# Expert blocks in expert order with gate and up weights loaded once, and down products in plain float32

## The chip, the cores and the metric

The program runs on one core of one Trainium2 chip. The metric is the device time in microseconds of one execution. Three executions of the kernel before took 2405.3 to 2410.84 us, with a median of 2410.56.

## What is computed

A batch of 512 tokens of width 1024 goes through two layers of a first block (three kinds of attention, a dense feed-forward) and one layer of a second block, whose last part is a mixture of 16 experts. Only this last part is touched:

```python
g_prob, g_idx = lax.top_k(softmax(ht @ w_group_router + group_bias), 1)      # one group of 4
e_val, e_loc = lax.top_k(softmax(in_group expert logits), 2)                 # two of its 4 experts
weights = g_prob * e_val / sum(e_val)
a = einsum('td,edf->tef', ht, w_e_gate)      # 1024 -> 256
u = einsum('td,edf->tef', ht, w_e_up)
hid = silu(a) * u * gates
out = hid.reshape(t, 16 * 256) @ w_e_down.reshape(16 * 256, 1024)
```

Each token uses 2 of the 16 experts, so there are 1024 (token, expert) rows. All data are float32. With the reference's inputs the experts get 60, 54, 61, 51, 62, 60, 63, 71, 75, 66, 80, 77, 63, 55, 76 and 50 of them.

## The kernel before

Everything is written engine by engine, with semaphores counted; a stage is a block of five instruction streams (SyncE, ScalarE, VectorE, GpSimd, TensorE) that ends in a barrier of all of them. A float32 product is done as three products of "float32r" operands: each operand is split in a high part, rounded by a ScalarE copy, and a low part, the VectorE difference (`hi*hi + lo*hi + hi*lo`).

`transpose_split` norms and transposes the tokens. Its SP stream calls `ExpertWeights.ahead` (line 2245), which loads gate/up and down weights of experts 0 and 1, in four gate/up loads and two down loads of 1 MB. `route` (line 2252) then loads the router's weights on the same queue (line 2294), makes the router's products, picks the experts, counts tokens by expert on TensorE and works out on VectorE, as one chain in which each operation waits for the last, the slot of each row (lines 2386 to 2408).

The rows stand in blocks of 128 slots. There are always BLOCKS = 23 of them: one for each expert, in the order of the experts, and SPILLS = 7 more, for experts with over 128 rows. Which expert a spill block belongs to is only known on the chip; a spare one takes expert 15. All 23 are computed. GpSimd scatters the rows into `moe_in` in DRAM (line 2464), eight indirect DMAs.

`experts` (line 2411) runs the blocks, with two buffers (b % 2) of everything. For a block b:

- SP loads gate/up (two halves of 1 MB, line 2476) and down weights (1 MB, line 2478) of block b's expert, two blocks ahead. It waits for `gu_lo_done` for each half and for `d_lo_done`, in the order gate/up half 0, half 1, down.
- ScalarE (loop at line 2548) copies y of block b-2 out, casts x of block b+1, casts gate/up half 0 of block b+1, stores y of b-2, casts the turned hidden rows of b-1 (`h_hi`), casts gate/up half 1, casts the down weights of b (`down_hi`) and applies silu (`gate`). It issues the loads of x and the stores of y, 512 KB each.
- VectorE (loop at line 2616) follows with the low parts in the same order (`x_lo`, `w_lo`, `h_lo`, `down_lo`) and with the gate times up product (`gated`).
- TensorE (loop at line 2681) turns x of block b+1 (`x_turn`, 8 transposes), makes the first half of up (`up(b, 0)`, 12 products of 512 columns), turns the hidden rows of b-1 (`h_turn`), makes the second half (`up(b, 1)`, 12 products) and the down product of b-1 (`down`, 12 products, waiting for `ht_lo_done` and `d_lo_done`).

`combine` gathers each token's two rows of `moe_out` and adds them to x. The lines named in the rows: 2510 and 2582 are the two parts of gate/up, 2502 of x, 2518 and 2589 of the hidden rows, 2525 and 2595 of the down weights; 2540 and 2611 copy y out; 2640, 2653, 2664 and 2676 are TensorE's x transposes, up products, hidden transposes and down products. Line 1067 lies in the first block's attention: a product of two float32 operands that are not split, 12 of them in each of two layers.

## Time and profile before

| | us |
|---|---|
| median of three executions | 2410.56 |
| the profiled execution | 2403.36 |
| its span in the trace | 2401.6 |
| TensorE products busy | 2096.2 (87%) |
| VectorE busy | 1252.7 (52%) |
| ScalarE busy | 847.9 (35%) |
| DMA mean over the span | 110 GB/s |

The profile's span runs from the first to the last instruction. Busy shares are averages over the whole program, and the expert stage is its last tenth, so they tell little of it: it has to be read by stretches. Records of products have their ends modelled, and overlap; the distance from one start to the next is what a product costs, its own duration is longer. In the rows PE is TensorE (PEld its weight loads), DVE VectorE, ACT ScalarE, SPq and ACTq the DMA issues of SyncE and ScalarE. `<-` names what ended an idle time.

### The profile page before, as it was taken

Reading aid. Unit: us, or ns where it says so; the run is one execution under the profiler, and the core shown is the slowest. Engines: PE = TensorE matmul, PEld = TensorE weight load, DVE = VectorE, ACT = ScalarE, POOL = GpSimd, SP = SyncE. Lnnn points to the kernel's source line nnn. Section 1 sums busy time; section 2 is a strip of 40 time slices with the busy share of each in tenths; the row PEclk is TensorE's granted clock in tenths of the full one; section 3 lists DMA queues with packets and bytes.
Section 4 is the critical chain, followed back from the end, with each engine's and each line's share of the span. In section 5 each row is a group of like instructions: output and inputs, shape, how many; then the busy total and the mean of one; then the engine's idle time right before and its main releaser. Section 6 shows DMA issues by size and latency. Waiting matters only on the chain. (4 is left out here: it accounts for less than half of the span.)

```text
span 2401.6 us, 30205 instructions
## 1 busy us (share of the span) xinstructions
PE 2096.2 (87%) x11466; PEld 1769.4 (74%) x11466; DVE 1252.7 (52%) x2348; ACT 847.9 (35%) x1381; POOL 500.3 (21%) x342
## 2 busy tenths in 40 slices
PE   6988899799999699798979999988799999459994
PEld 6788677688888588776758888867787878347773
DVE  3676453544443547835454444438952232358895
ACT  3434332422221245333332221214334351147772
POOL 2653320000000136433100000004353334010001
PEclk9999888899999799888879999998899999679997
DMA  3111100512220121110033212106545531269995
GB/s 137 53 54 36 36 1 1 188 71 92 105 105 18 59 71 54 36 36 18 1 124 121 83 75 105 70 8 178 80 123 170 173 105 36 115 256 399 402 412 211
DMA packets 60623, 265.11 MB, mean 110 GB/s; under 512 B 15568, under 2 KB 20304, under 8 KB 36048
## 3 DMA queue, kind: packets, MB, share of 16 engines
q1 hardware_dynamic: 51568, 230.91, 27.7%
q10 hardware_dynamic: 6624, 24.12, 2.6%
q0 software_dynamic: 2304, 8.39, 0.9%
q8 instruction: 80, 1.31, 0.2%
q14 instruction: 47, 0.39, 0.1%
HBM read 240.36 MB, written 35.09 MB: 115 GB/s over the span
## 5 line engine op out<-in xcount | busy, mean ns | idle before, releaser
L415 PE MATMUL ffn_up<-f_hi,ffn_gu_hi 128*128 128x512 f32 x704 | 275.9, 392 | 15.2 <-DVE ffn_gu_lo L386 12.4
L415 PE MATMUL ffn_up<-f_lo,ffn_gu_hi 128*128 128x512 f32 x704 | 275.2, 391 | 0.0
L415 PE MATMUL ffn_up<-f_hi,ffn_gu_lo 128*128 128x512 f32 x704 | 275.0, 391 | 0.0
L1028 PE MATMUL fill_ps<-mix_whi,h_hi 128*128 128x256 f32 (+1 forms) x704 | 214.6, 305 | 15.3 <-DVE mix_wlo L914 8.3
L1028 PE MATMUL fill_ps<-mix_whi,h_lo 128*128 128x256 f32 (+1 forms) x704 | 205.2, 291 | 0.0
L1028 PE MATMUL fill_ps<-mix_wlo,h_hi 128*128 128x256 f32 (+1 forms) x704 | 205.0, 291 | 0.0
L369 DVE TENSOR_TENSOR ffn_silu<-ffn_silu,ffn_up 128x512 f32<-128x512 f32 x44 | 30.3, 688 | 292.9 <-ACT ffn_silu L341 292.9
L415 PEld LDWEIGHTS ffn_up<-f_hi,ffn_gu_hi 128*128 128x128 f32 x704 | 133.1, 189 | 44.0 <-DVE ffn_gu_lo L386 12.9
L1028 PEld LDWEIGHTS fill_ps<-mix_whi,h_hi 128*128 128x128 f32 x704 | 141.7, 201 | 29.3 <-issue 9.2
L381 DVE TENSOR_TENSOR x<-ffn_down,x 128x512 f32<-128x512 f32 x176 | 119.7, 690 | 80.5 <-PE ffn_down L430 79.7
L1485 POOL TENSOR_TENSOR w_lo<-two_raw,w_hi 128x1024 fp32r<-128x1024 f32 x48 | 123.9, 2596 | 168.6 <-ACT w_hi L1568 168.6
L1108 PEld LDWEIGHTS o_ps<-values,prob_t 128*128 128x128 f32 x800 | 119.0, 214 | 54.1 <-DVE prob_t L896 42.5
L1108 PE MATMUL o_ps<-values,prob_t 128*128 128x64 f32 x800 | 123.4, 291 | 38.3 <-DVE prob_t L896 34.8
L616 POOL TENSOR_TENSOR mix_wlo<-mix_raw,mix_whi 128x1024 fp32r<-128x1024 f32 x56 | 141.2, 2531 | 70.0 <-ACT mix_whi L675 60.2
L415 PEld LDWEIGHTS ffn_up<-f_hi,ffn_gu_lo 128*128 128x128 f32 x704 | 133.0, 189 | 28.0
L415 PEld LDWEIGHTS ffn_up<-f_lo,ffn_gu_hi 128*128 128x128 f32 x704 | 133.0, 189 | 27.6
L341 ACT ACTIVATE ffn_silu<-ffn_up 128x512 f32<-128x512 f32 x44 | 26.3, 598 | 343.6 <-PE ffn_up L415 343.6
L1028 PEld LDWEIGHTS fill_ps<-mix_whi,h_lo 128*128 128x128 f32 x704 | 142.0, 202 | 0.6
L1028 PEld LDWEIGHTS fill_ps<-mix_wlo,h_hi 128*128 128x128 f32 x704 | 141.6, 201 | 0.0
L887 DVE CUSTOM_DVE_ANT_0 s_ps<-s_ps,const 128x128 f32<-128x128 f32 (+1 forms) x124 | 58.9, 475 | 156.9 <-issue 156.9
L742 ACT ACTIVATE prob<-s_ps,neg_max 128x128 f32<-128x128 f32 (+3 forms) x160 | 84.5, 528 | 149.8 <-DVE neg_max L887 149.8
L430 PE MATMUL ffn_down<-ffn_d_hi,ffn_hid_hi 128*128 128x512 f32 x352 | 136.9, 389 | 0.0
(422 smaller groups left out, 5166.3 us busy)
## 6 DMA issues: line engine op xcount, KB each, us to landing
moe_raw_gu<-in_w_e_gu SPq DMA_DIRECT2D x46, 1024.0 KB, 11.9
mix_raw<-in_w_mix SPq DMA_DIRECT2D x30, 1024.0 KB, 4.9
two_raw<-in_w_two SPq DMA_DIRECT2D x25, 1024.0 KB, 5.1
moe_raw_d<-in_w_e_down SPq DMA_DIRECT2D x23, 1024.0 KB, 8.4
ffn_raw_gu<-in_w_gate SPq DMA_DIRECT2D x22, 1024.0 KB, 4.9
ffn_raw_gu<-in_w_up SPq DMA_DIRECT2D x22, 1024.0 KB, 6.2
ffn_raw_d<-in_w_down SPq DMA_DIRECT2D x22, 1024.0 KB, 4.8
moe_in<-in_zero SPq DMA_DIRECT2D x23, 512.0 KB, 7.7
```

Of the source, the lines that this page charges most:

```text
L341: nc.scalar.activation(act_t[:, b, :], up_ps[0][b][:], ACT.Silu).then_inc(silu_done, 1)
L369: nc.vector.tensor_tensor(act_t[:, b, :], act_t[:, b, :], up_ps[1][b][:], ALU.mult).then_inc(prod_done, 1)
L381: nc.vector.tensor_tensor(x_nt, down_ps[n % 4][:], x_nt, ALU.add).then_inc(added, 1)
L415: last = nc.tensor.matmul(up_ps[m][b][:], ww[:, m, k, b * P:(b + 1) * P], aw[:, k, :], start=n == 0, stop=n == 3 * KD - 1)
L430: last = nc.tensor.matmul(down_ps[n % 4][:], aw[:, k, t * P:(t + 1) * P], ww[:, k, c * 512:(c + 1) * 512], start=i == 0, stop=i == 3 * HB - 1)
L616: nc.gpsimd.tensor_tensor(w_lo[s][:, cols], w_raw[s][:, cols], w_hi[s][:, cols].bitcast(F32), ALU.subtract).then_inc(lo_done, 1)
L742: nc.scalar.activation(prob[i][:], s_ps[n % 3][:, 0:(i + 1) * P], ACT.Exp, bias=neg_max[:, i:i + 1], scale=-1.0, accum_out=row_sum[a % 2][ ...
L887: nc.vector.tensor_tensor_reduce(out=s, in0=s, in1=bias, scale=-(DIFF_D if DIF0 <= a < DSA0 else HEAD) ** -0.5, scalar=-NEG * 10, op0=ALU. ...
L1028: last = nc.tensor.matmul(b[:, 0:cols], aw[:, k, t * P:(t + 1) * P], ww[:, k, 0:cols], start=k == 0 and n == 0, stop=k == KD - 1 and n == 2)
L1108: last = nc.tensor.matmul(o_ps[:, i * HEAD:(i + 1) * HEAD], prob_t[n % 2][:, b * P:(b + 1) * P], val[:, b, v, :], start=b == 0, stop=b == i)
L1485: nc.gpsimd.tensor_tensor(w_lo[s][:, cols], w_raw[s][:, cols], w_hi[s][:, cols].bitcast(F32), ALU.subtract).then_inc(lo_done, 1)
```

## The change

The blocks stand in the order of the experts: all blocks of expert 0, all of expert 1, and so on; what is spare comes last and takes expert 15. VectorE works out, beside the slots, a plan of 101 integers: for each block the number of experts begun up to it, which of two gate/up buffers it reads and which expert's down weights it needs, and for each expert how many split halves must be done before its buffer is free.

SP loads gate/up once per expert, 16 times, both halves after the last split of the expert two before, and counts up `gu_ready` when an expert's weights are in. ScalarE and VectorE read the block's buffer number from the plan into a register; ScalarE also reads the count to wait for.

Down weights are no longer split. They are loaded from ScalarE's queue into four slots (expert 0's ahead, three more once the scatter is over, then one for each block), with the expert's number read from the plan, and TensorE multiplies them as they are with the hidden rows as they are: 4 float32 products for each block in place of 12. The hidden rows leave PSUM in one ScalarE copy (`h_out`), which now stands after the second gate/up half; the first half (`w_hi(b + 1, 0)`) stands at the head of ScalarE's and VectorE's step. The splits `h_lo`, `down_hi` and `down_lo` are gone. Ahead of the routing five loads are issued, not six. The diff, cut to its core:

```diff
+PLAN_UPTO, PLAN_PLACE, PLAN_DONE, PLAN_HALVES = 0, BLOCKS, 2 * BLOCKS, 2 * BLOCKS + EXPERTS
+PLAN_DOWN = PLAN_HALVES + EXPERTS
+PLAN = PLAN_DOWN + BLOCKS
+DOWN_SLOTS = 4
...
-        self.gu = [core.sb(f"moe_raw_gu{s}", [P, KD, 2 * HID], ctx=ctx) for s in range(2)]
-        self.down = [core.sb(f"moe_raw_d{s}", [P, HB, D], ctx=ctx) for s in range(2)]
+        self.gu = core.sb("moe_raw_gu", [P, 2, KD, 2 * HID], ctx=ctx)
+        self.down = core.sb("moe_raw_d", [P, DOWN_SLOTS, HB, D], ctx=ctx)
         self.gu_in = [[core.sem(f"moe_gu_in{s}{h}", ctx) for h in range(2)] for s in range(2)]
-        self.down_in = [core.sem(f"moe_d_in{s}", ctx) for s in range(2)]
+        self.down_in = [core.sem(f"moe_d_in{s}", ctx) for s in range(DOWN_SLOTS)]
...
     def ahead(self, sp):
         for s in range(2):
             for h in range(2):
                 self.load_gu(sp, s, s, h)
-            self.load_down(sp, s, s)
-def route(core, w, hi, lo, share, slot, spill_of):
+        self.load_down(sp, 0, 0)
...
+                tt(first, upto, more, ALU.subtract)
+                base = more
+                link(nc.vector.scalar_tensor_tensor(base, first, 1.0 * P, const[:, C_OWN:C_OWN + EXPERTS], ALU.mult, ALU.add))
+                own = place[:, 0]
+                tt(own, before_ps[:].rearrange("p (t e) -> p t e", t=TB), bcast(base.unsqueeze(1), [P, TB, EXPERTS]), ALU.add)
...
+                expert = const[0:1, C_EXPERT:C_EXPERT + EXPERTS]
+                tt(first[0:1], first[0:1], expert, ALU.add)
+                tt(upto[0:1], upto[0:1], expert, ALU.add)
+                shape = [1, BLOCKS, EXPERTS]
+                tt(grid_f[:], bcast(first[0:1].unsqueeze(1), shape), bcast(const[0:1, C_COUNT:C_COUNT + BLOCKS].unsqueeze(2), shape), ALU.is_le)
+                link(nc.vector.tensor_reduce(plan_f[:, PLAN_UPTO:PLAN_UPTO + BLOCKS], grid_f[:], AX, ALU.add))
+                link(nc.vector.tensor_scalar(plan_f[:, PLAN_DOWN:PLAN_DOWN + BLOCKS], plan_f[:, PLAN_UPTO:PLAN_UPTO + BLOCKS],
+                                             -1.0, None, ALU.add))
+                tt(grid_f[:], grid_f[:], bcast(const[0:1, C_SIGN:C_SIGN + EXPERTS].unsqueeze(1), shape), ALU.mult)
+                link(nc.vector.tensor_reduce(plan_f[:, PLAN_PLACE:PLAN_PLACE + BLOCKS], grid_f[:], AX, ALU.add))
+                link(nc.vector.tensor_scalar(plan_f[:, PLAN_PLACE:PLAN_PLACE + BLOCKS], plan_f[:, PLAN_PLACE:PLAN_PLACE + BLOCKS],
+                                             -1.0, 1.0, ALU.mult, ALU.add))
+                link(nc.vector.tensor_scalar(plan_f[:, PLAN_DONE:PLAN_DONE + EXPERTS], upto[0:1], 1.0, 1.0, ALU.mult, ALU.add))
+                link(nc.vector.tensor_scalar(plan_f[:, PLAN_HALVES:PLAN_HALVES + EXPERTS], upto[0:1], 2.0, 2.0, ALU.mult, ALU.add))
+                link(nc.vector.tensor_copy(plan[:], plan_f[:]))
...
+        def place_of(engine, b):
+            n = PLAN_PLACE + b
+            return engine.value_load(plan[0:1, n:n + 1], min_val=0, max_val=1)
+        def upto_of(engine, b):
+            n = PLAN_UPTO + b
+            return engine.value_load(plan[0:1, n:n + 1], min_val=1, max_val=EXPERTS)
+        def raw_gu(place, h):
+            return w_moe.gu[:, bass.ds(place, 1), h * HK:(h + 1) * HK, :].rearrange("p s k n -> p (s k) n")
...
-                spills = [sp.value_load(spill_of[0:1, j:j + 1], min_val=0, max_val=EXPERTS - 1) for j in range(SPILLS)]
-                for b in range(2, BLOCKS):
-                    s = b % 2
-                    e = b if b < EXPERTS else spills[b - EXPERTS]
+                def gu_there(e):
                     for h in range(2):
-                        sp.wait_ge(gu_lo_done, 2 * (b - 2) + h + 1)
-                        w_moe.load_gu(sp, e, s, h)
-                    sp.wait_ge(d_lo_done, b - 1)
-                    w_moe.load_down(sp, e, s)
+                        sp.wait_ge(gu_in[e % 2][h], 16 * (e // 2 + 1))
+                    sp.sem_inc(gu_ready, 1)
+                for e in range(EXPERTS):
+                    if e >= 2:
+                        n = PLAN_HALVES + e - 2
+                        gu_used = sp.value_load(plan[0:1, n:n + 1], min_val=2, max_val=2 * BLOCKS)
+                    if e >= 2:
+                        gu_there(e - 1)
+                        sp.wait_ge(gu_lo_done, gu_used)
+                        for h in range(2):
+                            w_moe.load_gu(sp, e, e % 2, h)
+                    if e == 0:
+                        gu_there(0)
+                gu_there(EXPERTS - 1)
...
+                def load_down(b):
+                    n = PLAN_DOWN + b
+                    w_moe.load_down(act, act.value_load(plan[0:1, n:n + 1], min_val=0, max_val=EXPERTS - 1), b % DOWN_SLOTS)
...
-                    act.wait_ge(gu_in[s][h], 16 * (b // 2 + 1))
+                    if h == 0:
+                        place[b] = place_of(act, b)
+                        act.wait_ge(gu_ready, upto_of(act, b))
                     if b >= 2:
                         act.wait_ge(up_sum, b - 1)
                     nc.scalar.copy(gu_hi[s][:, h * HK:(h + 1) * HK, :],
-                                   w_moe.gu[s][:, h * HK:(h + 1) * HK, :]).then_inc(gu_hi_done, 1)
-                def h_hi(b):
+                                   raw_gu(place[b], h)).then_inc(gu_hi_done, 1)
+                def h_out(b):
                     s = b % 2
                     act.wait_ge(h_turned, b + 1)
                     if b >= 2:
                         act.wait_ge(down_sum, 2 * (b - 1))
-                    nc.scalar.copy(ht_hi[s][:], ht_ps[:].rearrange("p (k n) -> p k n", k=HB)).then_inc(ht_hi_done, 1)
-                def down_hi(b):
-                    s = b % 2
-                    act.wait_ge(d_in[s], 16 * (b // 2 + 1))
-                    if b >= 2:
-                        act.wait_ge(down_sum, 2 * (b - 1))
-                    nc.scalar.copy(d_hi[s][:], w_moe.down[s][:]).then_inc(d_hi_done, 1)
+                    nc.scalar.copy(ht[s][:], ht_ps[:].rearrange("p (k n) -> p k n", k=HB)).then_inc(ht_done, 1)
...
+                for b in range(1, DOWN_SLOTS):
+                    load_down(b)
                 x_hi(0)
                 for b in range(BLOCKS):
+                    if b + 1 < BLOCKS:
+                        w_hi(b + 1, 0)
                     if b >= 2:
                         y_half(b - 2)
                     if b + 1 < BLOCKS:
                         x_hi(b + 1)
-                        w_hi(b + 1, 0)
                     if b >= 2:
                         store_y(b - 2)
-                    if b >= 1:
-                        h_hi(b - 1)
+                    if b >= 2 and b - 2 + DOWN_SLOTS < BLOCKS:
+                        act.wait_ge(down_sum, 2 * (b - 1))
+                        load_down(b - 2 + DOWN_SLOTS)
                     if b + 1 < BLOCKS:
                         w_hi(b + 1, 1)
-                    down_hi(b)
+                    if b >= 1:
+                        h_out(b - 1)
                     gate(b)
...
+                    if b + 1 < BLOCKS:
+                        w_lo(b + 1, 0)
                     if b >= 2:
                         y_half(b - 2)
                     if b + 1 < BLOCKS:
                         x_lo(b + 1)
-                        w_lo(b + 1, 0)
-                    if b >= 1:
-                        h_lo(b - 1)
-                    if b + 1 < BLOCKS:
                         w_lo(b + 1, 1)
-                    down_lo(b)
                     gated(b)
                 y_half(BLOCKS - 2)
-                h_lo(BLOCKS - 1)
...
-                    pe.wait_ge(ht_lo_done, b + 1)
-                    pe.wait_ge(d_lo_done, b + 1)
+                    pe.wait_ge(ht_done, b + 1)
+                    pe.wait_ge(d_in[b % DOWN_SLOTS], 16 * (b // DOWN_SLOTS + 1))
                     for c in range(2):
                         if b >= 1:
                             pe.wait_ge((y_act, y_dve)[c], b)
                         for k in range(HB):
-                            for n, (aw, ww) in enumerate(((ht_hi, d_hi), (ht_lo, d_hi), (ht_hi, d_lo))):
-                                last = nc.tensor.matmul(down_ps[c][:], aw[s][:, k, :], ww[s][:, k, c * HD:(c + 1) * HD],
-                                                        start=k == 0 and n == 0, stop=k == HB - 1 and n == 2)
+                            last = nc.tensor.matmul(down_ps[c][:], ht[s][:, k, :], w_moe.down[:, b % DOWN_SLOTS, k, c * HD:(c + 1) * HD], start=k == 0, stop=k == HB - 1)
                         last.then_inc(down_sum, 1)
```

## Rows read from the trace of the kernel before

**Rows 1.** Busy table 2155 to 2350: us, PE, PEld, DVE, ACT, POOL; clock, DMA share, GB/s.

```profile
2155.00:2350.00 195.00, 181.84 (x869) 144.78 (x868) 174.71 (x152) 144.82 (x151) 0.00 (x0) 1.00 1.01 403
```

**Rows 2.** Waits, 2145 to 2355 us: us in total, times, longest.

```profile
ACT moe_gu_hi L2510 <- DMA moe_raw_gu<-in_w_e_gu: 18.1, 32, 1.6
PE moe_down_ps L2676 <- DVE moe_ht_lo L2589: 14.1, 21, 1.9
...
SPq L2243 <- DVE moe_d_lo L2595: 176.8, 20, 10.9
```

**Rows 3.** Timeline of TensorE, one block's step: start us, us, what.

```profile
2346.67 1.03 PE L2640 MATMUL moe_xt_ps<-const,moe_rows 128*128 128x128 f32 x8
2347.46 0.48 PE L2653 MATMUL moe_up_ps<-moe_gu_hi,moe_xt_hi 128*128 128x512 f32 x1
...
2350.30 0.38 PE L2664 MATMUL moe_ht_ps<-const,moe_hid 128*128 128x128 f32 x2
2350.43 0.48 PE L2653 MATMUL moe_up_ps<-moe_gu_hi,moe_xt_hi 128*128 128x512 f32 x1
...
2353.06 0.39 PE L2653 MATMUL moe_up_ps<-moe_gu_lo,moe_xt_hi 128*128 128x512 f32 x1
2353.87 0.50 PE L2676 MATMUL moe_down_ps<-moe_d_hi,moe_ht_hi 128*128 128x512 f32 x1 [0.42 <-DVE moe_ht_lo L2589]
...
2356.73 0.39 PE L2653 MATMUL moe_up_ps<-moe_gu_hi,moe_xt_hi 128*128 128x512 f32 x1
```

**Rows 4.** Timeline of TensorE, first and last hidden rows turned.

```profile
2143.68 0.44 PE L2664 MATMUL moe_ht_ps<-const,moe_hid 128*128 128x128 f32 x2 [0.42 <-DVE moe_hid L2603]
...
2365.15 0.38 PE L2664 MATMUL moe_ht_ps<-const,moe_hid 128*128 128x128 f32 x2
```

**Rows 5.** Line 1067, plain float32: instructions (ns min/median/max), then timeline of weight loads.

```profile
L1067 PE MATMUL s_ps<-mix_out x48: 376/587/1006, 72.1 to 891.1; 64*128 64x256 f32 x16, 64*128 64x384 f32 x16, 64*128 64x512 f32 x16
...
889.26 0.19 PEld L1067 LDWEIGHTS s_ps<-mix_out 64*128 64x128 f32 x1 [0.24 <-issue]
889.69 0.19 PEld L1067 LDWEIGHTS s_ps<-mix_out 64*128 64x128 f32 x1 [0.24 <-issue]
```

**Rows 6.** Groups by line, 2145 to 2350: busy us, mean ns | idle before.

```profile
L2582 DVE TENSOR_TENSOR moe_gu_lo<-moe_raw_gu,moe_gu_hi 128x2048 fp32r<-128x2048 f32 x40 | 91.6, 2291 | 21.1 <-ACT moe_gu_hi L2510 20.6
L2510 ACT CAST moe_gu_hi<-moe_raw_gu 128x2048 fp32r<-128x2048 f32 x40 | 76.4, 1911 | 18.0 <-DMA moe_raw_gu<-in_w_e_gu 17.8
...
L2502 ACT CAST moe_xt_hi<-moe_xt_ps 128x512 fp32r<-128x512 f32 x40 | 21.5, 591 | 34.0 <-PE moe_xt_ps L2640 34.0
...
L2540 ACT COPY moe_rows<-moe_down_ps 128x512 f32<-128x512 f32 x20 | 11.6, 578 | 0.6 <-PE moe_down_ps L2676 0.6
L2589 DVE TENSOR_TENSOR moe_ht_lo<-moe_ht_ps,moe_ht_hi 128x256 fp32r<-128x256 f32 x20 | 8.3, 418 | 0.0
...
L2518 ACT CAST moe_ht_hi<-moe_ht_ps 128x256 fp32r<-128x256 f32 x19 | 6.9, 365 | 0.0
```

**Rows 7.** Line 2470 on SP, register loads: ns min/median/max, first and last start.

```profile
L2470 SPq TENSOR_LOAD <-moe_spill_of x7: 261/278/542, 2102.5 to 2106.6; - x7
```

**Rows 8.** Line 2492, y stores: ns min/median/max of the issue on ScalarE's queue.

```profile
L2492 ACTq DMA_DIRECT2D moe_out<-moe_rows x23: 326/326/363, 2152.8 to 2371.3; - x23
```

**Rows 9.** DMA issues, 2145 to 2350: count, size, median us to landing.

```profile
moe_raw_gu<-in_w_e_gu SPq DMA_DIRECT2D x38, 1024.0 KB, 12.1
```

**Rows 10.** Timeline of VectorE at the end of the routing.

```profile
2099.19 0.17 DVE L2393 SCALAR_TENSOR_TENSOR route_extra<-route_extra,const 128x16 f32<-128x16 f32 x1
2099.39 0.22 DVE L2397 SCALAR_TENSOR_TENSOR route_place<-route_before_ps,route_extra 128x64 f32<-128x64 f32 x1
...
2101.22 0.26 DVE L2336 TENSOR_TENSOR route_spill_f<-route_extra,const 1x112 f32<-1x112 f32 x1
```

**Rows 11.** DMA issues of the whole span: size, us from issue to landing.

```profile
route_raw<-in_w_route SPq DMA_DIRECT2D x1, 80.0 KB, 4.0
...
feature<-in_feature SPq DMA_DIRECT2D x1, 12.0 KB, 2.4
```

More of the change, by code:

```diff
@@ L2248, in ahead, with route @@
                 self.load_gu(sp, s, s, h)
-            self.load_down(sp, s, s)
-def route(core, w, hi, lo, share, slot, spill_of):
+        self.load_down(sp, 0, 0)
+def route(core, w, hi, lo, share, slot, plan):
     nc = core.nc
@@ L2386, in _ @@
                 dve.wait_ge(counted, 1)
-                more, upto, spill = (extra[:, n] for n in range(3))
+                more, upto, first = (extra[:, n] for n in range(3))
                 link(nc.vector.tensor_scalar(more, count_ps[:], 1.0 * P, None, ALU.is_gt))
@@ L2422, in experts @@
         gu_lo = [core.sb(f"moe_gu_lo{s}", [P, KD, 2 * HID], F32R, ctx=st) for s in range(2)]
-        d_hi = [core.sb(f"moe_d_hi{s}", [P, HB, D], F32R, ctx=st) for s in range(2)]
-        d_lo = [core.sb(f"moe_d_lo{s}", [P, HB, D], F32R, ctx=st) for s in range(2)]
         xt_hi = [core.sb(f"moe_xt_hi{s}", [P, KD, P], F32R, ctx=st) for s in range(2)]
@@ L2428, in experts @@
         hid = [core.sb(f"moe_hid{s}", [P, HID], ctx=st) for s in range(2)]
-        ht_hi = [core.sb(f"moe_ht_hi{s}", [P, HB, P], F32R, ctx=st) for s in range(2)]
-        ht_lo = [core.sb(f"moe_ht_lo{s}", [P, HB, P], F32R, ctx=st) for s in range(2)]
+        ht = [core.sb(f"moe_ht{s}", [P, HB, P], ctx=st) for s in range(2)]
         y = [rows[:, s, :] for s in range(2)]
@@ L2449, in experts @@
         h_turned = core.sem("moe_h_turned", st)
-        ht_hi_done = core.sem("moe_ht_hi_done", st)
-        ht_lo_done = core.sem("moe_ht_lo_done", st)
+        ht_done = core.sem("moe_ht_done", st)
         down_sum = core.sem("moe_down_sum", st)
@@ L2769, in second_block @@
                                 rows=(rows, gain_row, w["ffn_gain2"].partition_broadcast(P)))
-                route(core, w, hi, lo, share, slot, spill_of)
-            experts(core, w_moe, rows, slot, spill_of)
+                route(core, w, hi, lo, share, slot, plan)
+            experts(core, w_moe, rows, slot, plan)
             combine(core, share, slot, out)
```

59 lines of the change are left out of this document (21 added, 38 removed).

## The prediction

> **What bounds the kernel now.** Of the 2401.6 us only the expert stage, its routing and the first loads are touched, so I read that stretch alone. First the busy-time table over its steady part [rows 1]: in 195 us TensorE is busy for 182, VectorE for 175, ScalarE for 145, the DMA engines are full (share 1.01, 403 GB/s), and the granted clock is 1.00 (the 2.4 GHz level). Nothing is slack by much, so the question is which of three nearly full resources sets the pace and which is next. Then the table of waits [rows 2]: TensorE waits 14.1 us for the low half of the turned hidden rows, ScalarE 18.1 us for gate/up weights, and the SP queue stands 176.8 us in front of its down load until VectorE has split the previous one; the next gate/up loads queue behind that. So loads are late, the splits are late behind them, and TensorE loses a little in each block.
>
> The pace: the first block's hidden rows are turned at 2143.68 and the last block's at 2365.15 [rows 4], 221.5 us for 22 steps. Of these 20 are whole; one lacks the turning of a next block's x, one is half an up product and a down product. TensorE's own work in a step [rows 3]: x turned 0.79 (2346.67 to 2347.46), first half of up 2.84 (to 2350.30), hidden turned 0.13, second half 2.86 (last start 2353.06 and one spacing of 0.23), wait, down 2.86 (2353.87 to 2356.73). That is 9.48 us. 20 x 9.48 + 8.69 + 5.72 = 204.0, so 17.5 us of the 221.5 are waits. More than that can't be won while TensorE does this work.
>
> **Down products in plain float32.** Each block had 12 products of 512 columns, 0.23 us apart; now it has 4. The nearest plain float32 product in this trace is the indexer's (line 1067, both operands float32): 24 products in the program give 48 records [rows 5], so one product is two records, and weight loads of 512-column records stand 0.43 us apart (889.26, 889.69) at full clock. 0.427 is two passes of 512 columns at 2.4 GHz, where a product of the split form takes one (0.213) and some. 4 x 2 x 0.427 + 0.1 for the first record (0.50 for 0.39 in [rows 3]) is 3.52 us, against 2.86: +0.66 a block. Bounds: as two one-pass records 8 x 0.23 + 0.1 = 1.94 (-0.92); with a start-up in every record 8 x 0.53 = 4.2 (+1.4). I take 0.43: that row is the same kind of product over the same number of columns, and only its 64 rows for 128 differ. TensorE's step becomes 10.14 us.
>
> **The splits of the down weights and of the hidden rows** go. VectorE loses 2.29 (the down split has the shape of a gate/up half) and 0.42 of a step, ScalarE 1.91 [rows 6]. VectorE was busy 0.90 of the stretch in [rows 1], 9.2 of 10.3 us; with 6.5 left it is no bound. The hidden rows now leave PSUM in one ScalarE copy, but it is queued behind the second gate/up half. With t = 0 at the end of an up product (durations in [rows 6]): gate done 0.5 (as long as the hidden copy, and a handover); two register loads; first half 1.91; y half 0.58; the x casts, which need x turned at 3.52 + 1.03 = 4.55; y store, down load; second half 1.91; hidden copy 0.37. Seven register loads on SP start between 2102.5 and 2106.6, 0.68 us apart [rows 7]; none on ScalarE or VectorE is in the trace. Bounds: 0 (hidden behind the running copy) and 0.94 (the longest load, 0.54 for 0.28, each time); I take 0.67. A DMA issue is 0.33 [rows 8]. The copy ends at 0.5 + 1.3 + 1.9 + 0.6 = 4.3, casts to 5.8 with the x load's issue, 7.1, 9.0, 9.4. Down can start at 10.14, so there is 0.7 us of cover; without it each late us delays TensorE by about half of that or more.
>
> **Gate/up loaded once per expert.** The experts get 50 to 80 tokens each with these inputs (from the reference), so none fills a second block: blocks 0 to 15 are experts 0 to 15 as before, and the 7 spare blocks all take expert 15. So 7 x 2.10 = 14.7 MB of gate/up loads go, all at the end. In blocks 2 to 15 a step still moves 2.10 + 1.05 + 0.52 + 0.52 = 4.19 MB. At 403 GB/s that is 10.4 us, at the pace measured (221.5 less the short ends, 10.3) a little less: DMA and TensorE are level there, and in the last blocks DMA needs only 5.2 us and TensorE alone decides. What relieves the earlier ones: three down loads go out beside the first block, where the queues are not full, and down loads no longer stand in front of gate/up in SP's queue. What burdens them: both halves are now requested only after the second half's VectorE split, and both must be there before ScalarE takes the first. From that request (t = 9.4 - 0.4 + 2.3 = 11.3) to the need two steps on (20.28 + 1.8 = 22.1) there are 10.8 us, plus the 0.7 of cover. Loads now land 12.1 us after issue (median) [rows 9], with the previous expert's and a down load ahead in their queue; with 1.05 MB (2.6 us) out of that queue I take 9.5, so it fits.
>
> The steps then sum to 20 x 10.14 + 9.35 + 6.38 = 218.5, against 221.5: **-2.9 us**. If DMA paces the 12 steps of the early experts at 10.4, it is +0.2 instead.
>
> **Routing.** On VectorE's chain, which ends before the barrier that releases the scatter, a 16-element operation takes 0.20 us from start to start, a 112-element one 0.26 and the same gap of 0.03, 0.29 [rows 10]: about 0.19 and 1 ns an element. Removed: two of 64 (0.52) and three for the spills (0.8). Added: four of 368 elements (0.56 each, 2.24) and seven small ones up to 101 (1.6). Net +2.5 us, all on the path, since ScalarE, TensorE and GpSimd stand at that barrier. In return one 1 MB load less stands ahead of the router weights. Their load landed 4.0 us after issue; a 12 KB load with nothing ahead took 2.4 [rows 11], TensorE waits for it through two splits, and 1 MB is 2.5 us at this rate: -1.4 (bounds -1.6 and 0). Net **+1.1**.
>
> **Start and end of the stage.** The scatter shares the DMA with the third expert's load, requested some 2 us later now; total bytes are the same, so 0, bounds -1.5 and +1.4. The first block's hidden rows no longer wait behind a down split: the 0.42 us in [rows 4] goes, **-0.4**. The last block: down +0.66, no low half (0.42 and a handover) before it, **+0.2**. The three early down loads cost ScalarE about 3 us while it waits for the first x; cover enough.
>
> **Sum:** -2.9 + 1.1 - 0.4 + 0.2 = -2.0 us. The profiled execution took 2403.36 us (span 2401.6) and would take 2401.4. The median of the three runs is 2410.56, 7.2 above it, so the forecast for the median is 2408.5.
>
> The Trainium skill, in "DMA: Bandwidth & Descriptors", section Specifications, states an HBM limit of about 358 GB/s for a core. The trace moves 403 over 195 us [rows 1], so here the measurement decides. By that limit 4.19 MB would take 11.7 us, the kernel before could not run at 10.3 a step, and the sum would be about +18; rival D is its mechanism, priced from this case's rate.
>
> **Rivals.**
> A. Late weights (slower). One mechanism: ScalarE stands at the head of its step for the whole expert's gate/up load, and y, x and hidden copies queue behind it. The loop is landing time L + 9.5 us of ScalarE and VectorE work (1.8 to 11.3) over two steps. L of 12.1 as today gives 10.8 a step, 0.66 lost in 12 steps, +8 and a sum of +6; from L = 12.4 it is slower by 0.3%. I price it at L = 13.3: 1.25 lost, +15, the sum +13: 2423.5. For: L reaches past 12 today, requests go out later. Against: the queue is shorter, DMA is relieved first.
> B. Register loads drain ScalarE (slower). Three a step; at 1.5 us its own work is 6.3 (2 x 1.91, 2 x 0.59, 0.58, and 0.37 twice) + 4.5 + 1.0 for three DMA issues = 11.8 a step, over all 21: +35, 2445. Against: the SP rows.
> C. Plain float32 is cheaper than the indexer's row (faster). At 1.94 a down product TensorE needs 8.6; the first experts stay at DMA's 10.3, the 8 load-free steps fall to 9.3: -8, and the sum is -7.5: 2403.
> D. The DMA engines give less beside the new mix of queues. A tenth less, 363 GB/s, makes 13 steps of 11.5: +18, 2426.5. Nothing in the trace points to it.
> E. The weights aren't loaded once. The requests are counted by expert, so I give it nothing.
>
> **How the numbers follow.** Forecast 0.62, A 0.20, B 0.08, D 0.02, C 0.08. The forecast's own ends, from the bounds above, are 2405.5 and 2414. The range goes from C to A, 2402 to 2424, and leaves out B, D and A's far end. The measurement tells 0.3% (7.2 us) from no change: faster 0.08, same 0.62, slower 0.30.
>
> **What would show it.** Right: down records 0.43 us apart, eight a block; from first to last hidden turn 218 to 219 us; TensorE nearly without waits from then on; DMA share near 0.5 in the last seven blocks with no step shorter for it; VectorE's share in the stage down to about 0.7; the routing chain 2.5 us longer, the router load landing in under 3. Wrong: TensorE or ScalarE waiting for the gate/up load (A), gaps on ScalarE before every first half in the spare blocks too (B), a down product of 2 us (C).

## The result, and the profile after

The changed kernel took 2417.03 us (median of 20 runs, 2405.78 to 2423.52), the kernel before 2404.73 (20 runs, 2396.67 to 2410.84) beside it: a ratio of 1.0047, interval [1.0035, 1.0060]. It is slower by half a per cent, beyond the 0.3% that can be told from no change, where the forecast was a tenth of a per cent faster. The time lies inside the range of 2402 to 2424, but by rival A's case and not by the forecast's. The forecast also started from a median of three executions, 2410.56, that lay 5.8 us above the median of twenty: as a difference the change costs 12.3 us where 2.0 us of gain were forecast.

The profiled execution has a span of 2419.8 us, 18.2 more than the one before. Timeline of TensorE after the change: first hidden turn, one step in the spare blocks, last hidden turn (start us, us, what).

```profile
2145.36 0.38 PE L2688 MATMUL moe_ht_ps<-const,moe_hid 128*128 128x128 f32 x2
...
2326.72 0.38 PE L2688 MATMUL moe_ht_ps<-const,moe_hid 128*128 128x128 f32 x2
...
2329.88 3.70 PE L2699 MATMUL moe_down_ps<-moe_raw_d,moe_ht 128*128 128x512 f32 x8
2333.42 1.04 PE L2664 MATMUL moe_xt_ps<-const,moe_rows 128*128 128x128 f32 x8
...
2337.04 0.38 PE L2688 MATMUL moe_ht_ps<-const,moe_hid 128*128 128x128 f32 x2
...
2383.31 0.38 PE L2688 MATMUL moe_ht_ps<-const,moe_hid 128*128 128x128 f32 x2
```

From first to last turn it is now 237.95 us, against 221.5 in [rows 4] and 218.5 forecast. That is 16.5 of the 18.2. The rest (the two executions are level ahead of it: the tokens' transposes before the router start at 2061.97 and 2061.91): the routing's last operation ends at 2102.92 (before: 2101.96, two operations behind the last of [rows 10]), the first x is turned 1.05 us later after that than before, the first block's stretch is 0.3 shorter, and the tail from the last turn to the end is the same 36.5. Busy time by stretch, after: the fourteen steps in which new experts come, then the spare blocks (columns as in [rows 1]).

```profile
2145.40:2304.00 158.60, 144.40 (x579) 96.75 (x578) 96.19 (x85) 82.28 (x98) 0.00 (x0) 0.98 0.91 341
2304.00:2383.00 79.00, 78.81 (x319) 53.68 (x318) 45.30 (x42) 41.71 (x51) 0.00 (x0) 1.00 0.47 167
```

The two stretches are two different machines. In the second TensorE is busy all the time, DMA at half: six whole steps of 10.02 to 10.38 us, as the forecast had them. In the first TensorE lacks 14 us of 158.6, and the steps between hidden turns run 10.05, 12.11, 10.03, 12.73, 13.88, 10.03, 10.30, 11.16, 10.99, 11.59, 11.56, 10.74, 10.97, 14.80: 11.5 on average. VectorE has fallen from 0.90 in [rows 1] to 0.61 and ScalarE from 0.74 to 0.52. No engine is full, DMA moves 341 GB/s where it moved 403. When everything is below full, a loop of waits sets the pace. Waits in the stage, after (2140 to 2380 us; then SyncE's queue, 2130 to 2380; columns as in [rows 2]):

```profile
DVE moe_gu_lo L2622 <- ACT moe_gu_hi L2548: 86.3, 40, 4.3
ACT moe_gu_hi L2548 <- issue: 46.5, 25, 3.2
...
ACT moe_gu_hi L2548 <- SPq L2495: 27.6, 12, 4.1
...
PE moe_down_ps L2699 <- ACT moe_ht L2556: 14.2, 10, 2.8
...
SPq L2495 <- DMA moe_raw_gu<-in_w_e_gu: 120.9, 13, 12.2
SPq L2244 <- DVE moe_gu_lo L2622: 24.9, 5, 20.2
```

Read from the bottom. SyncE's time now goes to L2495, its wait for landed weights, 13 times for 120.9 us: that wait stands ahead of the next request, so one expert's load is in flight at a time. ScalarE stands 27.6 us for the announcement that follows it, and TensorE 14.2 us for the hidden copy behind that. One turn of the loop, on ScalarE's timeline:

```profile
2219.73 1.90 ACT L2548 CAST moe_gu_hi<-moe_raw_gu 128x2048 fp32r x1 [1.98 <-SPq L2495]
2221.54 0.58 ACT L2571 COPY moe_rows<-moe_down_ps 128x512 f32<-128x512 f32 x1
2221.96 0.33 ACTq L2516 DMA_DIRECT2D moe_rows<-moe_in  x1
2222.33 1.08 ACT L2538 CAST moe_xt_hi<-moe_xt_ps 128x512 fp32r<-128x512 f32 x2 [0.21 <-issue]
2224.75 0.33 ACTq L2526 DMA_DIRECT2D moe_out<-moe_rows  x1
2225.79 0.35 ACTq L2248 DMA_DIRECT2D moe_raw_d<-in_w_e_down  x1
2226.27 1.91 ACT L2548 CAST moe_gu_hi<-moe_raw_gu 128x2048 fp32r x1 [2.86 <-issue]
2228.08 0.36 ACT L2556 COPY moe_ht<-moe_ht_ps 128x256 f32<-128x256 f32 x1
...
2230.73 1.90 ACT L2548 CAST moe_gu_hi<-moe_raw_gu 128x2048 fp32r x1 [2.00 <-SPq L2495]
```

The same moments on VectorE's timeline:

```profile
2221.77 2.29 DVE L2622 TENSOR_TENSOR moe_gu_lo<-moe_raw_gu,moe_gu_hi 128x2048 fp32r<-128x2048 f32 x1 [1.98 <-ACT moe_gu_hi L2548]
2223.98 0.68 DVE L2639 COPY moe_rows<-moe_down_ps 128x512 f32<-128x512 f32 x1
...
2228.32 2.29 DVE L2622 TENSOR_TENSOR moe_gu_lo<-moe_raw_gu,moe_gu_hi 128x2048 fp32r<-128x2048 f32 x1 [2.46 <-ACT moe_gu_hi L2548]
```

And on SyncE's (two requests, 1 MB each, of one expert, and the first of the next):

```profile
2219.67 0.80 SPq L2244 DMA_DIRECT2D moe_raw_gu<-in_w_e_gu  x2
...
2230.67 0.33 SPq L2244 DMA_DIRECT2D moe_raw_gu<-in_w_e_gu  x1
```

An expert's weights are announced at 2219.7. ScalarE splits the first half, copies y, casts x by 2223.4, and then stands: its y store waits for VectorE's half of y, and VectorE has taken the residue of the first half first (2221.77), so that its y copy ends at 2224.66. The store goes at 2224.75, the down load at 2225.79, the second half's split at 2226.27, its residue ends at 2230.61, and the next request goes out at 2230.67. Announcement to request: 10.94 us. In the same stretch the load requested at 2219.67 lands and is split from 2230.73 on: 11.0 us at most. Loop: 10.94 + 11.0 over two steps is 11.0 a step, and one load at a time is 11.0 a step as well.

### The profile page after: what moved, and what is told of

The parts are those of the page before. It is cut to its first block and busy times, and to the rows that moved or that the text cites. A ratio compares the mean times of both kernels' runs of the same rounds, so it can differ in the third digit from the quotient of the medians.

```text
span 2419.8 us, 30308 instructions
## 1 busy us (share of the span) xinstructions
PE 2115.5 (87%) x11374; PEld 1756.4 (73%) x11374; DVE 1195.2 (49%) x2308; ACT 808.9 (33%) x1358; POOL 502.6 (21%) x342
## 5 line engine op out<-in xcount | busy, mean ns | idle before, releaser
L420 PE MATMUL ffn_up<-f_hi,ffn_gu_hi 128*128 128x512 f32 x704 | 276.1, 392 | 15.0 <-DVE ffn_gu_lo L391 12.2
L420 PEld LDWEIGHTS ffn_up<-f_hi,ffn_gu_hi 128*128 128x128 f32 x704 | 133.2, 189 | 44.4 <-DVE ffn_gu_lo L391 12.9
L2622 DVE TENSOR_TENSOR moe_gu_lo<-moe_raw_gu,moe_gu_hi 128x2048 fp32r<-128x2048 f32 x46 | 105.4, 2292 | 91.7 <-ACT moe_gu_hi L2548 91.6
```

Of the source, the lines that this page charges most:

```text
L420: last = nc.tensor.matmul(up_ps[m][b][:], ww[:, m, k, b * P:(b + 1) * P], aw[:, k, :], start=n == 0, stop=n == 3 * KD - 1)
L2622: nc.vector.tensor_tensor(gu_lo[s][:, h * HK:(h + 1) * HK, :], raw_gu(place[b], h), gu_hi[s][:, h * HK:(h + 1) * HK, :].bitcast(F32), ALU. ...
```

## The experiments

All are measured beside the kernel before on the same chip, and the ratios are to it. "Step" is the distance between hidden turns; a profile shows the steps of one execution, a ratio the medians of 6 to 12 executions of the experiment.

**e1: the request ahead of the announcement.**

```diff
                     if e >= 2:
-                        gu_there(e - 1)
                         sp.wait_ge(gu_lo_done, gu_used)
                         for h in range(2):
                             w_moe.load_gu(sp, e, e % 2, h)
+                        gu_there(e - 1)
```

> The changed kernel, but SP requests an expert's gate/up load before it stands waiting for the previous expert's to land. In the changed kernel's trace one expert's load is in flight at a time: SP's next request follows each landing by 0.05 to 2 us, and the 14 steps of the expert blocks take 11.5 us each, the spare ones 10.2. Theory S (one load in flight): the steps of the expert blocks fall to 10.2 to 10.5, the stage by 14 us or more, 0.4 to 0.6% off the changed kernel, so level with the kernel before (ratio 0.997 to 1.001). Rival D (the DMA rate and the late request after the second split are enough by themselves): the steps stay at 11 or more, ratio above 1.003. Rival R (register loads on ScalarE): steps stay as they are, since those loads stay.

Measured 2425.42 us (6 executions), ratio 1.0092 [1.0065, 1.0119]: worse than the change itself, where theory S expected 0.997 to 1.001. ScalarE's timeline:

```profile
2209.39 1.90 ACT L2548 CAST moe_gu_hi<-moe_raw_gu 128x2048 fp32r x1 [2.92 <-SPq L2495]
...
2215.93 1.90 ACT L2548 CAST moe_gu_hi<-moe_raw_gu 128x2048 fp32r x1 [3.18 <-issue]
...
2221.45 1.90 ACT L2548 CAST moe_gu_hi<-moe_raw_gu 128x2048 fp32r x1 [3.06 <-SPq L2495]
```

The first halves are 12.06 us apart. The announcement of one expert now waits behind the request of the next, which waits for the splits of the one before: the 11 us of ScalarE and VectorE work, which could spread over two steps, now lie in each step. SyncE's waits agree: 123.0 us in 12 waits for VectorE's splits between 2140 and 2310, and 7.5 for landings. The experiment made a new order on SyncE while it undid the old one, so it says nothing on the old one by itself, only that SyncE's order has a price.

**e2: GpSimd announces, SyncE only requests.** Its first two announcements stand ahead of the scatter, the others behind it.

```diff
             def _(pool):
+                for e in range(2):
+                    gu_there(e)
...
+                for e in range(2, EXPERTS):
+                    gu_there(e)
...
-                        gu_there(e - 1)
                         sp.wait_ge(gu_lo_done, gu_used)
```

> The changed kernel, but the waits for the landings and the count that ScalarE reads are moved to GpSimd, which is idle after its scatter; SP only waits for the buffer and requests. Theory S: as with the request ahead of the wait, steps of 10.2 to 10.5 and ratio 0.996 to 1.001; a little better than that kernel, since no announcement waits for a split. If only the order on SP counted and not the wait as such, both would be equal. Rivals D and R: above 1.003.

Measured 2417.79 us, ratio 1.0065 [1.0045, 1.0086]: no gain, where theory S expected 0.996 to 1.001 and its rivals more than 1.003. Its profiled execution has the steps shorter (first to last turn 228.8 us, the first fourteen 10.8 on average), but that execution was 6 us below its median and the one of the change 5 above. So SyncE's order is not the whole cause.

**e3: the down part alone, on the kernel before.** Plain float32 down products on raw weights in four slots, one hidden copy; the weights' requests, 23 gate/up loads included, stay on SyncE as they were.

```diff
-                    sp.wait_ge(d_lo_done, b - 1)
-                    w_moe.load_down(sp, e, s)
+                    if b >= DOWN_SLOTS:
+                        sp.wait_ge(down_sum, 2 * (b - DOWN_SLOTS + 1))
+                    w_moe.load_down(sp, e, b % DOWN_SLOTS)
...
-                            for n, (aw, ww) in enumerate(((ht_hi, d_hi), (ht_lo, d_hi), (ht_hi, d_lo))):
+                            last = nc.tensor.matmul(down_ps[c][:], ht[s][:, k, :], w_moe.down[b % DOWN_SLOTS][:, k, c * HD:(c + 1) * HD],
```

> The kernel before with one part of the change: down products in plain float32 on raw down weights in four buffers, hidden rows out in one copy. Block order, gate/up loads (23 experts' worth) and queues as before. The forecast's price is 0.66 us of TensorE a block: a step of 10.14 us TensorE-bound, and DMA as before at 10.3, so steps of 10.2 to 10.4 in all 22 and a ratio of 0.999 to 1.002. If plain float32 were the cause of the loss (rival F, with waits at its operands), the ratio would be 1.004 or more.

Measured 2397.5 us, ratio 0.9978 [0.9960, 0.9995]: faster than both kernels, and below the 0.999 to 1.002 that was expected, with steps of 10.2 to 10.4. Both prices in that expectation were too high: TensorE's step (10.14) and the pace of DMA (10.3). Busy time of its stage:

```profile
2150.00:2290.00 140.00, 140.00 (x587) 97.94 (x587) 94.81 (x85) 82.71 (x99) 0.00 (x0) 1.00 1.01 421
```

TensorE is busy 140.00 of 140 us and every whole step is 10.03 us. The splits taken off VectorE and ScalarE are worth more than the longer down product costs. All that the change loses is in its other half: the loading once and the order that goes with it.

**e4: no numbers from the plan.** The changed kernel with constants for slot, landed count, down expert and request. One of its lines:

```diff
-            return engine.value_load(plan[0:1, n:n + 1], min_val=1, max_val=EXPERTS)
+            return min(b, EXPERTS - 1) + 1
```

It leaves out the dependence on the routing, here and in e5 to e8 and e11.

> The changed kernel with every register load of the plan replaced by the constant that these inputs give (buffer, count, down expert, halves); SP's order is left. It leaves out the dependence on the routing. Theory S: ScalarE starts its first half some 1.2 us earlier only where the weights are there; the landing loop stays, steps 11.0 to 11.5, ratio 1.003 to 1.005. Rival R: the steps fall to about 10.2 and the ratio to 1.000.

Measured 2414.93 us, ratio 1.0051 [1.0033, 1.0070]: what the change itself has. The spare blocks' steps become 10.03 each, so the register loads cost up to 0.35 us there. In the loop they cost more. ScalarE's two halves of one expert, then VectorE's residue of the second:

```profile
2213.46 1.91 ACT L2548 CAST moe_gu_hi<-moe_raw_gu 128x2048 fp32r<-128x2048 f32 x1 [3.56 <-SPq L2495]
...
2219.24 1.90 ACT L2548 CAST moe_gu_hi<-moe_raw_gu 128x2048 fp32r<-128x2048 f32 x1 [2.42 <-DVE moe_rows L2639]
...
2221.17 2.29 DVE L2622 TENSOR_TENSOR moe_gu_lo<-moe_raw_gu,moe_gu_hi 128x2048 fp32r<-128x2048 f32 x1 [1.68 <-ACT moe_gu_hi L2548]
```

The halves are 5.78 us apart for 6.54, and from the announcement to the end of the second residue it is 10.0 us for 10.9. The time does not follow, since SyncE still has one load in flight: its 13 waits for landings take 126.3 us. So e4 shows that the register loads alone are not the cause; it cannot show what they cost once SyncE is free. Its profiled execution takes 228.6 us from turn to turn, as short as that of e2, with SyncE's wait kept.

**e5: ScalarE waits for the transfers itself (on e4).** Two loads may be in flight, the order on ScalarE and VectorE stays new.

```diff
-                        gu_there(e - 1)
                         sp.wait_ge(gu_lo_done, gu_used)
...
-                        act.wait_ge(gu_ready, upto_of(act, b))
+                        for g in range(2):
+                            act.wait_ge(gu_in[place[b]][g], 16 * (min(b, EXPERTS - 1) // 2 + 1))
```

> e4 (constants in place of the plan's numbers, so all experts have one block, as in these inputs) with SyncE's announcement of landed weights taken out: ScalarE waits for the two transfers of its expert itself, and SyncE only requests both halves once both halves of the expert two before are split. Two loads may now be in flight. Theory C (the chain from landing to the next request, 11.0 us in the trace of after, is what decides, with a landing of about 10.9): loop of 22 us over two steps, steps of 10.7 to 11.2 us in the first fourteen, ratio 1.003 to 1.006, about as e4. Theory S (SyncE's one-at-a-time order costs the time): steps fall to 10.03, ratio 0.998 to 1.000.

Measured 2406.03 us, ratio 1.0014 [0.9994, 1.0035]; first fourteen steps 10.02 to 11.72, 10.6 on average; first to last turn 224.1. Between the two theories: a part comes back, the loop of e5 is still over TensorE's step. Against e2, in which SyncE is free as well, e5 lacks the register loads and GpSimd's announcements, and its ratio is 0.5% lower (on another chip); which of the two that is was not tried.

**e6: each half requested when its own half is split (on e5).**

```diff
-                    sp.wait_ge(gu_lo_done, 2 * (e - 1))
                     for h in range(2):
+                        sp.wait_ge(gu_lo_done, 2 * (e - 2) + h + 1)
```

> e5 with one change: each half of an expert's weights is requested when its own half of the slot is split, not when both are. The first half's request comes about 10 us earlier in the loop. Theory C: the second half's request still stands where it did, but it has then half the bytes in front of it: its landing shortens from 10.9 to some 6 to 9 us, loop 17 to 20 us, steps 10.03 to 10.3, ratio 0.998 to 1.001. Theory D (DMA traffic alone sets the step: about the same bytes a step as before the change): no change from e5.

Measured 2397.7 us, ratio 0.9970 [0.9951, 0.9989]; every whole step 10.03 us. The waits for the hidden copy are down to one, of the last block:

```profile
PE moe_down_ps L2687 <- ACT moe_ht L2544: 1.4, 1, 1.4
```

**e7: ScalarE's split of a half waits for that half alone (on e6).**

```diff
-                        for g in range(2):
-                            act.wait_ge(gu_in[place[b]][g], 16 * (min(b, EXPERTS - 1) // 2 + 1))
+                    act.wait_ge(gu_in[place[b]][h], 16 * (min(b, EXPERTS - 1) // 2 + 1))
```

> e6 with one change: ScalarE's split of a half waits for that half alone, and not for the whole expert. Theory C: the last wait on weights goes, all steps 10.03 us, ratio 0.997 to 0.999, as e3. If e6 is already at 10.03 a step, no further gain. Rival: steps stay above 10.3, then it is not the request and its landing that hold the loop.

Measured 2399.25 us, ratio 0.9986 [0.9967, 1.0005], steps 10.03: no more to win, as the expectation has it for an e6 at the floor.

**e8: the order of the kernel before on ScalarE and VectorE (on e5).** Whole experts are still requested and awaited.

```diff
 ScalarE:
-                        w_hi(b + 1, 0)
                     if b >= 2:
                         y_half(b - 2)
                     if b + 1 < BLOCKS:
                         x_hi(b + 1)
+                        w_hi(b + 1, 0)
...
-                        w_hi(b + 1, 1)
                     if b >= 1:
                         h_out(b - 1)
+                    if b + 1 < BLOCKS:
+                        w_hi(b + 1, 1)
 VectorE:
-                        w_lo(b + 1, 0)
                     if b >= 2:
                         y_half(b - 2)
                     if b + 1 < BLOCKS:
                         x_lo(b + 1)
+                        w_lo(b + 1, 0)
```

> e5 with one change: ScalarE and VectorE take the instructions in the order of the kernel before (y copy and x casts first, then the first half's split; hidden copy ahead of the second half's split). Theory C says that the chain from landing to request then is no shorter by itself, since y, casts and the other engine's y half still stand between; the split after the landing starts later, but the second one ends sooner after the y store: loop within 1 us of e5, ratio within 0.002 of e5. Rival O (the new order, in which ScalarE's y store waits for VectorE's y half behind the first split, costs the time): steps fall to 10.03 to 10.3, ratio 0.998 to 1.001.

Measured 2397.37 us, ratio 0.9974 [0.9956, 0.9992], every whole step 10.03. Theory C's half of this expectation missed (loop within 1 us of e5), rival O's held: with constants and SyncE free, the order alone brings the floor.

**e9: the changed kernel with the old order alone, plan and SyncE's announcements kept.** The edit is that of e8, made in the changed kernel.

> The changed kernel itself, with its numbers from the plan and SyncE's announcements, and one thing undone: ScalarE and VectorE take the block's instructions in the order of the kernel before (y copy, x casts, then the first half's split; hidden copy ahead of the second half's split). Theory O (the new order is the fault by itself: in e8, on constants and with ScalarE waiting for the transfers itself, undoing it brought every step to about 10.03): steps 10.03 to 10.4, ratio 0.998 to 1.001. Theory O+S (the order and SyncE's one-at-a-time requests have to go together): steps about 10.6 to 11.2, ratio 1.002 to 1.005.

Measured 2411.34 us, ratio 1.0020 [1.0000, 1.0039]: theory O+S held, O missed. The first to the last turn takes 229.45 us. SyncE's waits:

```profile
SPq L2495 <- DMA moe_raw_gu<-in_w_e_gu: 123.8, 13, 12.9
```

Six steps of 10.03 at the start, then 15.01, 10.03, 10.55, 11.73, 11.14, 10.72, 14.27. With one load at a time no step can be shorter than a landing, and these take up to 12.9 us behind the end of their issue.

**e10: e2 with the old order.** The edit of e8, made in e2; the numbers still come from the plan.

> e2 (GpSimd announces the landed weights, SyncE only requests, numbers from the plan) with the order of the kernel before on ScalarE and VectorE. Both theories: steps 10.03 to 10.4, ratio 0.998 to 1.000; O+S says it beats e9 by 0.3% or more, O says it equals e9 within 0.2%.

Measured 2402.2 us, ratio 0.9989 [0.9972, 1.0006]. Busy time of its stage, and then the loop on ScalarE:

```profile
2150.00:2290.00 140.00, 140.00 (x587) 97.91 (x586) 95.30 (x84) 84.20 (x98) 0.00 (x0) 1.00 0.95 384
```

```profile
2218.18 1.91 ACT L2548 CAST moe_gu_hi<-moe_raw_gu 128x2048 fp32r x1 [0.18 <-issue]
...
2219.99 0.36 ACT L2556 COPY moe_ht<-moe_ht_ps 128x256 f32<-128x256 f32 x1
2220.26 1.92 ACT L2548 CAST moe_gu_hi<-moe_raw_gu 128x2048 fp32r x1
```

All whole steps are 10.03 us, with the register loads in place. First and second half are split back to back, 2.1 us apart where it was 6.54. VectorE's two residues follow in one run:

```profile
2220.23 4.50 DVE L2621 TENSOR_TENSOR moe_gu_lo<-moe_raw_gu,moe_gu_hi 128x2048 fp32r<-128x2048 f32 x2 [1.40 <-ACT moe_gu_hi L2548]
```

They are done at 2224.7, 6.5 us behind the first half's start, where the chain was 10.94. Against e9 (9 us slower, 13 us longer from turn to turn), it shows what SyncE's wait costs once the order is right.

**e11: VectorE alone in the old order (on e5).**

```diff
 VectorE:
-                        w_lo(b + 1, 0)
                     if b >= 2:
                         y_half(b - 2)
                     if b + 1 < BLOCKS:
                         x_lo(b + 1)
+                        w_lo(b + 1, 0)
```

> e5 (constants, ScalarE waits for the transfers itself) with VectorE alone in the order of the kernel before: its y half and x casts come ahead of the first half's residue, and ScalarE keeps the new order. Theory Y (in the new order ScalarE's y store waits for VectorE's y half, which is queued behind the residue of the first half, some 2.4 us a step, and the second half's split and the next request with it): VectorE's order is enough, steps fall from e5's to 10.03 to 10.3, ratio 0.997 to 1.000. Rival (what counts is ScalarE's own order: its wait for weights stands ahead of its y copy, so that late weights hold y, the store, the x casts and so TensorE): steps as in e5, ratio 1.001 to 1.003.

Measured 2401.35 us, ratio 0.9985 [0.9968, 1.0002], every whole step 10.03. ScalarE's timeline, still in the new order:

```profile
2223.69 1.90 ACT L2536 CAST moe_gu_hi<-moe_raw_gu 128x2048 fp32r<-128x2048 f32 x1 [1.53 <-DMA moe_raw_gu<-in_w_e_gu]
2225.50 0.58 ACT L2559 COPY moe_rows<-moe_down_ps 128x512 f32<-128x512 f32 x1
...
2226.55 0.34 ACTq L2513 DMA_DIRECT2D moe_out<-moe_rows  x1
...
2227.42 1.92 ACT L2536 CAST moe_gu_hi<-moe_raw_gu 128x2048 fp32r<-128x2048 f32 x1
```

The y store no longer waits, and the second half starts 3.73 us after the first instead of 5.77 in e5 (6.54 with register loads). ScalarE still waits for weights in 13 of the steps, up to 2.3 us, and TensorE does not feel it. So of the new order it is VectorE's residue ahead of its y half that does the harm, through ScalarE's y store. That is shown with constants and with SyncE free; e9 and e10 turn back the order of both engines.

The four that tell the two causes apart, ratio and first to last turn:

| | new order | old order |
|---|---|---|
| SyncE waits for a landing before it requests | 1.0047, 238.0 us (the change) | 1.0020, 229.5 us (e9) |
| SyncE only requests | 1.0065, 228.8 us (e2) | 0.9989, 216.2 us (e10) |

Both have to go before all steps are at TensorE's floor; with SyncE's wait gone and constants for the plan, a third way is e6's requests by half. What freeing SyncE alone is worth in the new order, these four do not show: the intervals of e2 and of the change overlap, and the 9 us between their profiles are no more than e4 has against the change with SyncE's wait kept (228.6). With constants, e4 to e5, it is 0.37% of the ratio, measured on two chips. Ratios of kernels at the floor also differ by what lies ahead of the stage: e10 and e11 both take 216.2 us from turn to turn, and their first turns stand at 2138.85 and 2148.38.

## Why the prediction was wrong

**The step that failed is the one of the gate/up loads: "with 1.05 MB (2.6 us) out of that queue I take 9.5, so it fits".** It set 9.5 us of landing against the 10.8 left by two steps and the work before the request. Both sizes missed, and a third bound was not seen.
- The ScalarE and VectorE part was put at 9.5 us (1.8 to 11.3); it is 10.94. The list had y store and down load between the x casts and the second half as issues of 0.33, and did not ask what the store waits for. It waits for VectorE's y half, and VectorE had a 2.29 us residue put ahead of that by the change. Of the 1.44 us missing, 1.24 lie between the two halves (6.54 for 5.3). The register load between them is not the reason: it was put at 0.67, and e4 gives 0.76 for it.
- The landing was put at 9.5. Requests of after and their landing (DMA issues, 2150 to 2350; count, size, median us):

```profile
moe_raw_gu<-in_w_e_gu SPq DMA_DIRECT2D x24, 1024.0 KB, 8.3
moe_raw_d<-in_w_e_down ACTq DMA_DIRECT2D x18, 1024.0 KB, 8.3
```

A half does land sooner than the 12.1 of [rows 9], but ScalarE waits for the second half of the pair, requested last: SyncE's 13 waits for it are 120.9 / 13 = 9.3 us on average, behind 0.8 us of issues and a register load: some 10.6 from the first request, and 11.0 in the turn shown above. The forecast used a half's landing where the pair's counts.
- SyncE's `gu_there(e - 1)` ahead of `load(e)` was in the diff. It makes the step no shorter than a pair's landing, and the prediction's chain never passed through SyncE's queue.

The sum of it: the fourteen steps took 160.9 us, 20.5 more than 14 x 10.03. A loop of 11.0 a step is 13.6 of them, the granted clock (below) 3.4; the 3.5 that are left I put down to landings longer than 11 (SyncE's longest wait is 12.2), and that is argued, not shown.

**Rival A** had this loop, at 0.20: "L + 9.5 us over two steps", without SyncE's wait and the y store's. With its own terms mended, (11.0 + 10.94) / 2, it gives the 11.0 of the trace. That its price of +13 comes so near the 12.3 measured is luck: it took L at 13.3 for 11.0 and the work at 9.5 for 10.94, and knew nothing of the clock. It should have been the forecast: the forecast stood on two unmeasured sizes, 9.5 + 9.5 us of loop against 20.3 of two steps and 0.7 of cover, a margin of 2 us that an error of 10% in each used up.

**Right:** the plain float32 product. Eight records a block from 2329.88 to 2333.42, 0.44 us each, 3.54 for 3.52 forecast. TensorE's step came out at 10.03 for 10.14 (the spare ones 10.03 in e4), the last blocks lasted 77.0 us for 76.6, and DMA at 0.47 there shortened nothing. Also right, in its net, the routing:

```profile
2099.68 0.53 DVE L2341 TENSOR_TENSOR route_grid_f<-route_extra,const 1x368 f32<-1x368 f32 x1
2100.24 0.52 DVE L2412 TENSOR_REDUCE route_plan_f<-route_grid_f 1x23 f32<-1x368 f32 x1
...
2102.72 0.20 DVE L2421 CAST moe_plan<-route_plan_f 1x101 int32<-1x101 f32 x1
```

An operation of 368 elements is 0.56 us from start to start, as forecast, the router load lands in 1.9 us for 4.0, and the chain ends 0.96 us later for +1.1. The router's first product starts 1.90 us earlier (2075.34 for 2077.24), which is past the bound of 1.6 in the prediction, and the chain on VectorE from the counts on is 2.37 longer for 2.5; the remaining 0.5 lies between them. The start of the first block gained 0.33 for 0.4. The scatter to the first x, taken at 0 with +1.4 as its end, is +1.05.

**Rival B** (register loads of 1.5 us that drain ScalarE in every block) is refuted by the spare blocks' steps and by e10, which keeps the loads and is at the floor; its price of 2445 also left out the -2.0 of the other terms. **C** (a product of 2 us) is refuted by the 3.54, **E** by 32 gate/up loads. **D** fell too, in the other direction: e10, with the change's own queues, moved 415 GB/s from 2150 to 2250 us (share 1.01) at steps of 10.03, and e3 421. So the sum's bound "if DMA paces at 403" was none. The Trainium skill, in "HBM Reference", section Specifications (TRN2), says that a core which streams alone gets well above the per-core share of 358 GB/s, about 425. The traces of e10 and e3 agree, with 415 and 421.

**What the change would have been:** e10 has it whole, with SyncE's wait gone and both engines in the old order, at 0.9989, and e3's half alone at 0.9978; the two intervals overlap, and turn to turn both take 216.2 us. Loading each expert once is worth nothing here by itself: in e3, with all 23 loads, TensorE is already busy throughout.

## What to carry to other kernels

When a change moves the point at which a buffer is requested, write the loop out as a list of instructions over every queue that it passes, the DMA queue of SyncE and each wait of a store on the *other* engine's half included, and compare it with the number of steps that the buffers allow. A margin of 2 us under two estimated sizes of 9.5 is no forecast. Keep short copies that another engine's store waits for ahead of long splits, and do not put a wait for one landing ahead of the next request on the same queue: with the order right, that wait cost 13 us from turn to turn (e9 against e10).

## What the runs showed of the hardware

**A wait on TensorE can cost more than itself.** The longest steps are longer than their wait. TensorE's timeline of after, four down products with the wait ahead of each:

```profile
2160.36 3.70 PE L2699 MATMUL moe_down_ps<-moe_raw_d,moe_ht 128*128 128x512 f32 x8 [1.82 <-ACT moe_ht L2556]
...
2183.10 3.70 PE L2699 MATMUL moe_down_ps<-moe_raw_d,moe_ht 128*128 128x512 f32 x8 [2.41 <-ACT moe_ht L2556]
...
2195.32 5.40 PE L2699 MATMUL moe_down_ps<-moe_raw_d,moe_ht 128*128 128x512 f32 x8 [1.90 <-ACT moe_ht L2556]
...
2297.45 5.40 PE L2699 MATMUL moe_down_ps<-moe_raw_d,moe_ht 128*128 128x512 f32 x8 [2.81 <-ACT moe_ht L2556]
```

And the busy time of that last step and the one after it (the clock is the third column from the end):

```profile
2291.50:2306.30 14.80, 11.99 (x43) 7.52 (x42) 10.13 (x10) 6.46 (x9) 0.00 (x0) 0.88 0.43 148
2306.30:2316.70 10.40, 10.32 (x44) 6.95 (x42) 6.55 (x6) 6.03 (x7) 0.00 (x0) 1.00 0.59 200
```

After a wait of 2.81 us the down product took 5.40 us for 3.70, the granted clock of the step was 0.88, so that part of it ran at the lower level (1.2 for 2.4 GHz), and the step was 14.80: 10.03, 2.81 and another 1.96. The same followed a wait of 1.90 (step 13.88, 1.95 more), and in e9 one of 3.01 (step 15.01). It did not follow the wait of 2.41 above. A step with a wait and no such fall is also 0.26 to 0.28 us longer than 10.03 and the wait (12.72 with 2.41), so the lower level itself took the 1.7 between 5.40 and 3.70: 3.4 us for the two steps of the change. e9 had two such steps as well. In e2 a wait of 2.42 was followed by a down product of 5.32. What tells the 2.41 from these was not tried.

**A register load takes 0.3 to 0.4 us by itself and 0.76 out of a chain.** Two of the plan's numbers on ScalarE, after (ns min/median/max), the slot and the count:

```profile
L2470 ACTq TENSOR_LOAD <-moe_plan x23: 273/385/1259, 2103.4 to 2360.5; - x23
L2475 ACTq TENSOR_LOAD <-moe_plan x23: 270/275/415, 2104.2 to 2361.1; - x23
```

The register operations behind each take another 0.15. Without the down expert's load the halves in e4 are 5.78 apart for 6.54, near the 0.67 that was taken from SyncE's rows.
